# A hybrid encoder layer on eight cores: modulation units moved into the attention steps, and a projection that sums both halves in one bank

## Chip, cores and metric

The kernel runs as one program on the eight cores of one Trainium2 chip; each core computes its own eight columns of a 64-column token grid, and no data passes between cores. The metric is the device time of the slowest core in microseconds (us). A span is the time from the first to the last instruction of one core in a profiled execution.

## The reference, cut to what matters

One encoder layer for a prompt of 512 tokens and a sample of 1024 tokens, width 1024, all in float32:

```python
mod = (silu(c) @ w_ada + b_ada)[:, None, :]
shift1, scale1, gate1, shift2, scale2, gate2 = split(mod, 6)
h = rmsnorm(x, g_attn) * (1 + scale1) + shift1
u, q, k, v = split(h @ w_in, ...)                 # 512 columns each
q, k = rmsnorm(q, g_q), rmsnorm(k, g_k)           # per head of 64
f_out = fourier_mix(u, w_fmix)                    # 2-D DFT, then a map per channel group
a_out = neighbourhood_attention(q, k, v, rpb)     # window 8 x 16 on the token grid
mix = concat([rmsnorm(f_out, g_fout), rmsnorm(a_out, g_aout)]) @ w_o
x = x + gate1 * mix
h2 = rmsnorm(x, g_ffn) * (1 + scale2) + shift2
return x + gate2 * ((silu(h2 @ w_gate) * (h2 @ w_up)) @ w_down)
```

## The kernel before

Activations lie with channels on the 128 partitions and the core's 192 own tokens (`OWN`) along the free dimension; for the keys and values a core holds 576 tokens (`KEYS`). Precision is kept by splitting each operand in a rounded high part and a residue: a product is high x high, high x low and low x high.

**Weights** come as 90 units of 512 KB (128 x 1024): units 0 to 3 the keys, then values and queries in turn (4 to 11), 12 to 15 the Fourier input (`UU`), 16 to 23 the output projection (`UO`), from 24 (`UG`) gate and up, then down. SyncE (the queue `sp`) asks for them in an order written out by hand, and waits in that order for the buffer of each: `slot_of` names the buffer, `before_of` the unit that was in it, and the semaphore `w_used` counts the units that TensorE has finished. ScalarE rounds each unit to its high part (`hi_w`), VectorE or, for the units in `LO_BY_POOL`, GpSimd makes the residue (`lo_w`). Buffers 5 to 7 lie where the Fourier input `hf` was, buffers 8 and 9 where the modulation's ring is, buffer 10 behind the attention's tiles.

**Modulation units.** `w_ada` comes in 24 units of 1 MB, in three groups of eight; group 0 gives shift1 and scale1, group 1 gate1 and shift2, group 2 scale2 and gate2. A unit is eight matmuls on TensorE (`ada_unit`). After a group, ScalarE copies the row out of its bank (`copy_mod`), TensorE turns it onto the partitions (`turn_mod`), VectorE adds the bias (`mods`). From unit 10 on the units share a ring of two buffers, so unit a is asked for when unit a - 2 has been used. Before the change two units follow each of the four key steps (8 to 15) and two each of the four value steps (16 to 23).

**Attention** is twelve steps in software pipeline (`STEPS`; per pair of heads two steps for the sample and one for the prompt). At step s TensorE makes the scores of s + 1, transposes the probabilities of s - 2 and multiplies those of s - 3 with the values; VectorE adds the bias and normalises, ScalarE does the exponential and the copies out of the banks. The four Fourier units (`fourier_u`), their maps (`fourier_map`) and the first halves of the projection (`out_mix(o, 0)`, the Fourier channels) are put between these as fillers. TensorE runs all this strictly in the written order.

**Projection.** For each of eight blocks o of output channels, `out_mix(o, 0)` multiplies the Fourier channels and `out_mix(o, 1)` the attention channels, each into a bank of its own, since each half has its own norm. VectorE adds the low parts, multiplies both halves with their reciprocal roots (`r_mix`), adds the halves, applies the gate, and makes the residues of the feed-forward input (`lo_h2`); it also makes the residue of one weight unit per block. The first gate/up pair follows tile by tile as its inputs come, then 21 pairs and the down projection.

Of the kernel before, what the change touches and what calls it, by code (L numbers as in the profile page):

```python
# [24 lines left out]
KT = D // 128  # L25
# [30 lines left out]
LO_BY_POOL = tuple(range(UU + FT, UO + 4)) + tuple(range(UG + 7, UD, 4))  # L56
# [67 lines left out]
def split_until(n):  # L124

    if n < UV[0]:
        return n + 5
    if n < UU:
        return max(n + 4, UV[0] + 4)
    if n < UG:  # L130
        return (21, 22, 23, 24, 25, 26, 27, 28)[n - UO]
    return min(n + 7, UNITS)


def layer(nc, x_tok, xt_own, w_ada, vec_t, weights, w_fmix, dft_c, tab_s, tab_p, bias_s, bias_p, mask_s, mask_p, y_t):
    ctx = ExitStack()
    with ctx:
# [5 lines left out]
        def at(name, shape, dt=F32, off=None):  # L143
# [72 lines left out]
        r_mix, sqx, r2 = at("r_mix", [128, 2, OWN], off=NORMS), at("sqx", [128, 2, OWN]), at("r2", [128, OWN])  # L216
# [13 lines left out]
        o_part, o_sum = (a[:, :, :, 0:OWN] for a in (gu_tmp, gu))  # L230
# [36 lines left out]
        f_summed, f_copied, f_squared = sem("f_summed"), sem("f_copied"), sem("f_squared")  # L267
        mix_summed, mix_rooted, mix_rstd = (sem(n) for n in ("mix_summed", "mix_rooted", "mix_rstd"))
        mix_hi_ready = sem("fourier_hi_ready"), sem("attention_hi_ready")
        mix_ready = sem("fourier_ready"), sem("attention_ready")  # L270
        o_half, o_added, o_scaled, o_summed, x1_ready, x1_squared, x1_summed, x1_rooted, x1_rstd = (
            sem(n) for n in ("o_half", "o_added", "o_scaled", "o_summed", "x1_ready", "x1_squared", "x1_summed", "x1_rooted",
                             "x1_rstd"))
# [17 lines left out]
        Q_BANK = (6, 4, 6, 4)  # L291
# [4 lines left out]
        G_BANK = (4, 2, 0, 6)  # L296
        D_BANK = (0, 1, 6, 7, 4, 5, 2, 3)
# [51 lines left out]

        DOWN_LATE, DOWN_AFTER = FF - 1, 36  # L350
# [6 lines left out]
        U_AT = {0: 0, 2: 1, 4: 2, 6: 3}  # L357
        SPLIT_AT = {0: 15, 2: 17, 4: 18, 6: 20}
        F_AT = {7: (0, 1), 8: (2, 3)}

        with nc.Block() as block:
            @block.sync
            def _(sp):
# [12 lines left out]
                def load_w(n):  # L376
# [3 lines left out]
                    after(sp, w_used, before_of(n) + 1 if before_of(n) >= 0 else UO if n >= UO else 0)  # L380
# [31 lines left out]

                for a in ADA_STEP[UK + 1]:
                    load_ada(a)
# [1031 lines left out]
```

## Time and profile before

| | |
|---|---|
| median of three runs | 396.06 us (394.82 to 397.62) |
| the profiled execution | 394.39 us; its slowest core spans 392.6 us, the other cores from 385.3 |
| TensorE busy | 363.9 us, 93% of the span |
| VectorE, ScalarE, GpSimd busy | 255.1, 212.9, 66.5 us |
| transfers | 84.63 MB, 216 GB/s on average |

Busy time of TensorE includes the modelled ends of its pipelined matmuls, so two rows of it can overlap; the distance between the starts of rows is the better price. In groups by line the columns are: line, engine, operation, tiles and shapes with the count, then busy us and mean ns of one, then idle time of the engine before them and what ended it.

### The profile page before, as it was taken

How to read it: one execution, taken by the hardware profiler on the slowest of the kernel's cores; microseconds unless marked ns; L12 is line 12 of the kernel's file. 1: busy time of each engine (PE TensorE's matmuls, PEld its weight loads, DVE VectorE, ACT ScalarE, POOL GpSimd, SP SyncE). 2: the span in 40 equal slices, each digit the busy share in tenths (PEclk: the TensorE clock that was granted, in tenths of full speed). 3: DMA queues.
4: the chain of work that ended last, by engine and by line, in shares of the span. 5: the costliest groups of instructions: out<-in, count | busy, mean ns of one | idle time of the engine just before them, and what ended most of it. 6: DMA issues, size and time to landing. Idle time of an engine off the chain costs nothing.

```text
span 392.6 us, 6158 instructions; the slowest of 8 cores (385.3 to 392.6 us)
## 1 busy us (share of the span) xinstructions
PE 363.9 (93%) x2404; PEld 321.8 (82%) x2404; DVE 255.1 (65%) x465; ACT 212.9 (54%) x406; POOL 66.5 (17%) x54
## 2 busy tenths in 40 slices
PE   0997989998999997999999969999999999999996
PEld 0994668777777564698879759999999999999996
DVE  2844318517775341484346998999999877599622
ACT  4844449723422214466776666966777776485400
POOL 0000000392000206413400001522223322000000
PEclk9999999999999999899999988999999999999999
DMA  7989995998778899222444642787777777739500
GB/s 182 358 253 308 336 333 178 278 340 262 241 245 235 288 322 350 108 74 87 133 190 132 212 141 97 222 225 227 234 230 218 232 227 231 225 114 355 166 12 20
DMA packets 21053, 84.63 MB, mean 216 GB/s; under 512 B 2448, under 2 KB 4128, under 8 KB 17824
## 3 DMA queue, kind: packets, MB, share of 16 engines
q1 hardware_dynamic: 20688, 81.98, 66.2%
q0 software_dynamic: 336, 2.26, 1.7%
q8 instruction: 19, 0.31, 0.3%
q14 instruction: 10, 0.08, 0.1%
HBM read 83.44 MB, written 0.79 MB: 215 GB/s over the span
## 4 chain that ended last, share of the span: by engine, by line
PE 65%; DMA 23%; DVE 6%; ACT 3%; SPq 2%; issue 1%; DVEq 0%; ACTq 0%
PE bank L1106 27%; DMA ada<-in_w_ada 22%; PE bank L1108 11%; PE bank L1030 4%; PE bank L1196 4%; PE bank L1003 3%; PE bank L1183 2%; PE bank L1098 2%; PE bank L1156 2%; PE bank L1224 2%; PE bank L1105 1%; DVE w_lo L715 1%; ACT m L522 1%; DMA vec<-in_vec_t 1%; PE bank L1209 1%
## 5 line engine op out<-in xcount | busy, mean ns | idle before, releaser
L1106 PE MATMUL bank<-h,w_hi 128*128 128x388 f32 (+1 forms) x384 | 113.7, 367 | 0.0
L715 DVE TENSOR_TENSOR w_lo<-w_raw,w_hi 128x1024 fp32r<-128x1024 f32 x76 | 90.4, 1219 | 24.6 <-ACT w_hi L469 24.6
L469 ACT ACTIVATE w_hi<-w_raw 128x1024 fp32r<-128x1024 f32 x90 | 90.9, 1048 | 12.2 <-DMA w_raw<-in_weights 12.1
L1108 PE MATMUL bank<-h,w_lo 128*128 128x194 f32 (+1 forms) x336 | 85.8, 255 | 0.0
L1106 PEld LDWEIGHTS bank<-h,w_hi 128*128 128x128 f32 x384 | 70.8, 193 | 0.8 <-issue 0.8
L1108 PEld LDWEIGHTS bank<-h,w_lo 128*128 128x128 f32 x336 | 65.6, 195 | 0.0
L462 POOL TENSOR_TENSOR w_lo<-w_raw,w_hi 128x1024 fp32r<-128x1024 f32 x14 | 37.6, 2693 | 128.0 <-ACT w_hi L469 128.0
L1106 PE MATMUL bank<-act_hl,w_hi 128*128 128x384 f32 x176 | 50.0, 358 | 0.0
L1108 PE MATMUL bank<-act_hl,w_lo 128*128 128x192 f32 x168 | 42.1, 250 | 0.0
L1003 PE MATMUL bank<-ada,silu_pad 128*32 128x512 f32 x192 | 25.6, 621 | 8.6 <-DMA ada<-in_w_ada 7.6
L1106 PEld LDWEIGHTS bank<-act_hl,w_hi 128*128 128x128 f32 x176 | 32.5, 188 | 0.0
L1108 PEld LDWEIGHTS bank<-act_hl,w_lo 128*128 128x128 f32 x168 | 32.1, 191 | 0.0
L1030 PE MATMUL bank<-ts_hi,x_hi 128*128 128x256 f32 x64 | 18.2, 306 | 12.4 <-DVE ts_hi L760 9.6
L441 POOL TENSOR_SCALAR hf<-hf,coef 128x256 f32<-128x256 f32 (+1 forms) x16 | 14.5, 922 | 73.5 <-DVE hf L347 73.5
L684 ACT ACTIVATE gu_tmp<-bank 128x388 f32<-128x388 f32 x22 | 10.9, 494 | 29.6 <-PE bank L1106 29.5
L1156 PE MATMUL bank<-w_hi,h 128*128 128x512 f32 (+1 forms) x80 | 25.1, 395 | 0.0
L1030 PEld LDWEIGHTS bank<-ts_hi,x_hi 128*128 128x128 f32 x64 | 12.5, 208 | 14.4 <-DVE ts_hi L760 9.6
L1098 PE MATMUL bank<-h,w_hi 128*128 128x288 f32 x128 | 22.8, 300 | 0.3 <-DVE h L801 0.2
L1098 PEld LDWEIGHTS bank<-h,w_hi 128*128 128x128 f32 x128 | 18.6, 189 | 3.2 <-issue 2.1
L1003 PEld LDWEIGHTS bank<-ada,silu_pad 128*32 128x32 f32 x192 | 4.3, 109 | 20.8 <-DMA ada<-in_w_ada 14.2
L1106 PE MATMUL bank<-mix_hl,w_hi 128*128 128x384 f32 x64 | 19.9, 369 | 0.3
L830 DVE RECIPROCAL rq<-rq 128x192 f32<-128x192 f32 x4 | 5.4, 1351 | 21.5 <-ACT rq L553 21.5
(161 smaller groups left out, 670.4 us busy)
## 6 DMA issues: line engine op xcount, KB each, us to landing
w_raw<-in_weights SPq DMA_DIRECT2D x90, 512.0 KB, 4.8
ada<-in_w_ada SPq DMA_DIRECT2D x24, 1024.0 KB, 11.1
x_raw<-in_x_tok SPq DMA_DIRECT2D x12, 512.0 KB, 11.0
nb_s<-in_bias_s POOLq DMA_DIRECT2D x1, 1536.0 KB, 15.3
ts_raw<-in_tab_s SPq DMA_DIRECT2D x1, 768.0 KB, 9.7
own<-in_xt_own SPq DMA_DIRECT2D x1, 768.0 KB, 12.0
y_t<-y SPq DMA_DIRECT2D x8, 96.0 KB, 2.6
nb_p<-in_bias_p POOLq DMA_DIRECT2D x1, 384.0 KB, 17.3
```

The lines of the kernel that those rows point to most:

```text
L441: pool.tensor_scalar(hf[:, k, :, c], hf[:, k, :, c], scalar_of(coef1, k, r), None, ALU.mult).then_inc(hf_scaled, 1)
L462: pool.tensor_tensor(w_lo[s][:], w_raw[s][:], w_hi[s][:].bitcast(F32), ALU.subtract).then_inc(w_ready["pool"], 1)
L469: act.activation(w_hi[s][:], w_raw[s][:], ACT.Copy).then_inc(w_hi_ready, 1)
L684: act.activation(gu_tmp[:, j % 2], bank[:, b:b + 2, MOVE:2 * MOVE], ACT.Copy).then_inc(gu_halved, 1)
L715: dve.tensor_tensor(w_lo[s][:], w_raw[s][:], w_hi[s][:].bitcast(F32), ALU.subtract).then_inc(w_ready["dve"], 1)
L1003: last = pe.matmul(bank[PAD * q:PAD * q + PAD, ADA_BANK[g]], silu_pad[:, k], ada[a][:, 512 * q:512 * q + 512], start=k == 0, stop=k == KT - 1)
L1030: last = pe.matmul(bank[:, k // 2, 256 * (k % 2):256 * (k % 2) + 256], x[X_BUF[t]][:, 128 * k:128 * k + 128], table[:, t], start=t == 0 an ...
L1098: last = pe.matmul(bank[:, K_BANK[j] + c, 0:KC], a[:, k], h[:, k, i, KC * c:KC * c + KC], start=k == 0 and a is hi and i == 0, stop=k == K ...
L1106: last = pe.matmul(out[:, 0:2 * n], w[0], both, start=start, stop=stop)
L1108: last = pe.matmul(out[:, 0:n], w[1], hi, start=False, stop=False)
L1156: last = pe.matmul(out, h[:, 2 * i + k, a, c], b[:, k], start=i == 0 and k == 0 and e == 0, stop=i == FT - 1 and k == 1 and e == 2)
L1196: last = pe.matmul(bank[:, U_BANK, 0:2 * OWN], a[:, k], b[:, k].rearrange("p c n -> p (c n)"), start=k == 0 and e == 0, stop=k == KT - 1 a ...
```

## The change

- Modulation units: one instead of two after each key and value step (8 to 15, groups 0 and 1 end there), and group 2 (units 16 to 23) inside the attention steps 1, 3, 5, 6, 7, 8, 9 and 10 (`ADA_TURN`). SyncE asks for each of them behind a named weight unit (`ADA_WITH`). Group 1 is turned at step 0, group 2 at step 12.
- Fillers: each Fourier unit is cut in two halves, one per step, in steps 0 to 7; the maps come at steps 3, 5, 7 and 9 through one bank; three first halves of the projection at steps 12 to 14 and two more behind the attention (`AHEAD` = 5 in all). The attention products use one bank instead of two.
- Weight splits: units 15 to 24 are split during the attention, all their residues on VectorE; GpSimd keeps only feed-forward units. In the projection four residues remain on VectorE (`SPLIT_O`).
- Projection: both halves of a block go into one bank. The attention half is scaled ahead with the ratio of the two norms and its gain, then rounded and split; the sum of both is scaled once with the Fourier norm.
- The masks and biases of the attention are asked for by GpSimd's queue after unit 11 instead of unit 19.
- Bank numbers change in places.

```diff
-LO_BY_POOL = tuple(range(UU + FT, UO + 4)) + tuple(range(UG + 7, UD, 4))
+LO_BY_POOL = tuple(range(UG + 7, UD, 4))
...
-        S_BANK, T_BANK, U_BANK, AV_BANK = (0, 1), (2, 3), 5, (6, 4)
-        F_BANK, MIX_SUM = (7, 5), (7, 6)
-        O_BANK, X1_SUM = (2, 0, 4), 6
+        S_BANK, T_BANK, U_BANK, AV_BANK, F_BANK = (0, 1), (2, 3), 5, 6, 4
+        MIX_SUM = F_BANK, AV_BANK
+        O_BANK, X1_SUM = (5, 0, 1, 2, 3, 7, 4, 6), 5
...
-        ADA_STEP = {UK + j: (ADA_GROUP + 2 * j, ADA_GROUP + 2 * j + 1) for j in range(FT)}
-        ADA_STEP |= {UV[j]: (2 * ADA_GROUP + 2 * j, 2 * ADA_GROUP + 2 * j + 1) for j in range(FT)}
+        ADA_STEP = {UK + j: ADA_GROUP + j for j in range(FT)} | {UV[j]: ADA_GROUP + FT + j for j in range(FT)}
+        ADA_WITH = {7: (12,), 8: (13,), 9: (14,), 11: (15,), 13: (16,), 15: (17,), 17: (18,), 18: (19,), 19: (20,), 20: (21,),
+                    21: (22,), 22: (23,)}
...
+        SPLIT_O = {1: 26, 4: 27, 6: 28, 7: 29}
...
-        U_AT = {0: 0, 2: 1, 4: 2, 6: 3}
-        SPLIT_AT = {0: 15, 2: 17, 4: 18, 6: 20}
-        F_AT = {7: (0, 1), 8: (2, 3)}
+        U_AT = {2 * g + half: (g, half) for g in range(FT) for half in range(2)}
+        F_AT = {2 * g + 3: g for g in range(FT)}
+        ADA_TURN = {1: 16, 3: 17, 5: 18, 6: 19, 7: 20, 8: 21, 9: 22, 10: 23}
+        SPLIT_AT = {1: 15, 2: 16, 4: 17, 5: 18, 7: 19, 8: 20, 9: 21, 10: 22, 11: 23, 13: 24}
+        OUT_AT = {12: 0, 13: 1, 14: 2}
+        AHEAD = 5
...
-                    after(sp, w_used, before_of(n) + 1 if before_of(n) >= 0 else UO if n >= UO else 0)
-                    if slots[slot_of(n)] in (ADA, ADA + 8192) and n < UG + RING_FF:
+                    if before_of(n) >= 0:
+                        sp.wait_ge(w_used, before_of(n) + 1)
+                    elif slot_of(n) in (8, 9):
                         sp.wait_ge(ada_used, ADA_UNITS)
-                    if slot_of(n) == RING_FF - 1 and n < UG + RING_FF:
+                    elif slot_of(n) == 10:
                         sp.wait_ge(mix_summed, 2)
+                    elif n >= UO:
+                        sp.wait_ge(w_used, UO)
...
+                for n in range(RING, UNITS):
                     load_w(n)
+                    for a in ADA_WITH.get(n, ()):
+                        load_ada(a)
...
                 for s in range(STEPS + 3):                       # ScalarE
...
+                    if s in U_AT and U_AT[s][1] == 0 and U_AT[s][0]:
+                        take_u(U_AT[s][0] - 1)
+                    if s == 2 * FT:
+                        take_u(FT - 1)
+                    if s in F_AT:
+                        hi_fourier_mix(F_AT[s])
+                    if s == 11:
+                        copy_mod(2)
+                    if s == STEPS:
+                        root_mix(0)
+                    if s in SPLIT_AT:
+                        hi_until(SPLIT_AT[s] + 1)
                 root_mix(1)
+                for i in range(FT):
+                    hi_attention_mix(i)
+                hi_until(26)
...
+                dve.wait_ge(mix_rooted, 2)                       # VectorE, after the steps
+                dve.reciprocal(r_mix[:, 1], r_mix[:, 1]).then_inc(mix_rstd, 1)
+                dve.wait_ge(mix_rstd, 2)
+                dve.tensor_tensor(r_mix[:, 1], r_mix[:, 1], r_mix[:, 0], ALU.mult).then_inc(mix_ratio, 1)
+                dve.wait_ge(mix_ratio, 1)
+                for k in range(FT, KT):
+                    dve.scalar_tensor_tensor(mix[:, k], mix[:, k], vec[:, V_GF + k:V_GF + k + 1], r_mix[:, 1], ALU.mult, ALU.mult
+                                             ).then_inc(mix_normed, 1)
+                for i in range(FT):
+                    lo_attention_mix(i)
...
                 for o in range(KT):                              # VectorE, projection
-                    lo_until(split_until(UO + o))
-                    b, i = O_BANK[o % len(O_BANK)], o % 2
+                    i = o % 2
                     dve.wait_ge(o_half, o + 1)
-                    dve.tensor_tensor(o_sum[:, i], bank[:, b:b + 2, 0:OWN], o_part[:, i], ALU.add).then_inc(o_added, 1)
+                    dve.tensor_tensor(o_sum[:, i], bank[:, O_BANK[o], 0:OWN], o_tmp[:, i], ALU.add).then_inc(o_added, 1)
+                    if o:
+                        lo_h2(o - 1, 0)
...
-                    dve.tensor_tensor(o_sum[:, i], o_sum[:, i], r_mix[:], ALU.mult).then_inc(o_scaled, 1)
+                    dve.tensor_tensor(o_sum[:, i], o_sum[:, i], r_mix[:, 2], ALU.mult).then_inc(o_scaled, 1)
...
-                    dve.tensor_tensor(o_tmp[:, i], o_sum[:, i, 0], o_sum[:, i, 1], ALU.add).then_inc(o_summed, 1)
...
+                    if o in SPLIT_O:
+                        lo_until(SPLIT_O[o])
...
+                    if s in F_AT:                                # TensorE, steps, behind attend(s - 3)
+                        fourier_map(F_AT[s])
+                    if s in ADA_TURN:
+                        ada_unit(ADA_TURN[s])
+                    if s in U_AT:
+                        fourier_u(*U_AT[s])
+                    if s == 12:
+                        turn_mod(2)
+                    if s == 11:
+                        pe.wait_ge(mix_ready[0], FT)
+                        mix_sums(0, f_squared)
+                    if s in OUT_AT:
+                        pe.wait_ge(s_biased, STEPS)
+                        out_mix(OUT_AT[s], 0)
...
+                mix_sums(1, a_squared)
                 pe.wait_ge(pt_ready, STEPS)
+                for o in range(len(OUT_AT), AHEAD):
+                    out_mix(o, 0)
+                pe.wait_ge(mod_ready, 12)
+                pe.wait_ge(mix_rooted, 2)
```

The four comments that name an engine are added here. On VectorE the third query is now normalised behind the addition of the fourth, ahead of the attention's first bias.

## Rows read from the trace of the kernel before

**Rows 1.** Head of the page.

```profile
span 392.6 us, 6158 instructions; the slowest of 8 cores (385.3 to 392.6 us)
```

**Rows 2.** TensorE's groups by line, key and value steps, 75.7 to 162.7 us.

```profile
L1003 PE MATMUL bank<-ada,silu_pad 128*32 128x512 f32 x128 | 17.3, 631 | 6.5 <-DMA ada<-in_w_ada 6.5
...
L1011 PE MATMUL bank<-pick,mrow 128*128 128x8 f32 x8 | 1.0, 246 | 0.0
```

**Rows 3.** Stretches: length, busy us (instructions) per engine, TensorE's granted clock, DMA share, GB/s.

```profile
106.40:162.70 56.30, 51.85 (x283) 35.26 (x283) 24.43 (x31) 14.89 (x25) 12.35 (x16) 0.97 0.81 264
157.40:160.80 3.40, 3.32 (x13) 1.66 (x14) 0.00 (x0) 0.41 (x2) 3.40 (x5) 0.50 0.26 106
162.70:209.40 46.70, 46.70 (x276) 40.09 (x275) 24.38 (x73) 33.77 (x92) 9.53 (x4) 1.00 0.32 113
189.60:193.00 3.40, 3.40 (x25) 2.84 (x23) 2.29 (x5) 2.80 (x10) 2.56 (x2) 1.00 0.26 65
193.00:201.50 8.50, 8.50 (x53) 6.76 (x51) 5.08 (x21) 7.07 (x27) 0.00 (x0) 1.00 0.93 345
195.00:200.00 5.00, 5.00 (x32) 4.09 (x31) 3.01 (x11) 4.82 (x17) 0.00 (x0) 1.00 1.02 388
232.50:239.30 6.80, 5.63 (x21) 5.63 (x21) 6.73 (x17) 3.11 (x8) 0.00 (x0) 0.50 0.06 22
```

**Rows 4.** Timeline of TensorE, attention's end and second gate/up pair.

```profile
207.01 0.44 PE L1106 MATMUL bank<-mix_hl,w_hi 128*128 128x384 f32 x1
...
208.26 1.46 PE L1236 MATMUL bank<-sq_mix,ones_all 128*128 128x192 f32 x8
...
241.85 0.48 PE L1106 MATMUL bank<-h,w_hi 128*128 128x388 f32 x1
```

**Rows 5.** VectorE's groups by line, projection, 213.6 to 240.5 us.

```profile
L715 DVE TENSOR_TENSOR w_lo<-w_raw,w_hi 128x1024 fp32r<-128x1024 f32 x8 | 9.7, 1213 | 0.0
L920 DVE SCALAR_TENSOR_TENSOR h<-own,coef,h 128x128 fp32r<-128x128 f32 (+1 forms) x16 | 5.0, 315 | 0.3 <-ACT h L660 0.3
L933 DVE TENSOR_TENSOR gu<-gu,r_mix 128x384 f32<-128x384 f32 x8 | 4.5, 556 | 0.1
L928 DVE TENSOR_TENSOR gu<-bank,gu_tmp 128x384 f32<-128x384 f32 x8 | 4.4, 553 | 0.0
L944 DVE SCALAR_TENSOR_TENSOR own<-o_tmp,mod,own 128x128 f32<-128x128 f32 (+1 forms) x16 | 4.4, 316 | 0.3
L941 DVE TENSOR_TENSOR o_tmp<-gu 128x192 f32<-128x192 f32 x8 | 2.8, 356 | 0.0
```

**Rows 6.** Chain of waits: start us, us on the chain, what.

```profile
106.52 1.85 PE bank L1003 x16
...
177.60 4.16 PE bank L1196 x24
...
181.98 0.80 PE bank L1224 x6
182.78 0.84 PE bank L1183 x2
183.62 0.33 PE bank L1209 x3
...
191.25 1.30 PE bank L1260 x8
```

**Rows 7.** Timeline of VectorE, at the attention's start and end.

```profile
165.12 2.36 DVE L715 TENSOR_TENSOR w_lo<-w_raw,w_hi 128x1024 fp32r<-128x1024 f32 x2 [1.38 <-ACT w_hi L469]
167.40 0.55 DVE L886 CUSTOM_DVE_ANT_0 p<-bank,nb_s 128x384 f32<-128x384 f32 x1
...
210.09 2.56 DVE L878 RECIPROCAL r_mix<-r_mix 128x192 f32<-128x192 f32 x2 [1.31 <-ACT r_mix L597]
```

**Rows 8.** Timeline of ScalarE, copies out of the banks in one step.

```profile
181.80 0.49 ACT L616 ACTIVATE ut<-bank 128x384 f32<-128x384 f32 x1 [1.79 <-PE bank L1196]
...
182.82 0.27 ACT L641 ACTIVATE mix<-bank 64x128 f32<-64x128 f32 x1 [0.21 <-PE bank L1224]
```

More of the change, by code:

```diff
@@ L636, in _ @@
                         j, i, n = key_parts(w)
[L637 removed]
+                        part = bank[:, AV_BANK, 0:128]
                         act.wait_ge(a_summed, w + 1)
@@ L902, in _ @@
-                lo_mix(KT - 1)
-                rstd_mix(0)
-                rstd_mix(1)
-                def gated(o, b, gate, base, out, half_done, done):
-                    for i in range(2):
-                        if i:
-                            dve.wait_ge(half_done, 2 * o + 2)
-                        for r, c in PARTS:
-                            part = bank[:, b, OWN * i + c.start:OWN * i + c.stop]
-                            dve.scalar_tensor_tensor((out[:, o] if i else o_tmp[:, o % 2])[:, c], part, mod_of(gate, o, r),
-                                                     (o_tmp[:, o % 2] if i else base[:, o])[:, c], ALU.mult, ALU.add
-                                                     ).then_inc(done if i else half_done, 1)
+                    if s - 1 in SPLIT_AT:
+                        lo_until(SPLIT_AT[s - 1] + 1)
@@ new lines, in _, with gated_half @@
+                for i in range(FT):
+                    lo_attention_mix(i)
+                def gated_half(o, i, b, gate, base, out, half_done, done):
+                    if i:
+                        dve.wait_ge(half_done, 2 * o + 2)
+                    for r, c in PARTS:
+                        part = bank[:, b, OWN * i + c.start:OWN * i + c.stop]
+                        dve.scalar_tensor_tensor((out[:, o] if i else o_tmp[:, o % 2])[:, c], part, mod_of(gate, o, r),
+                                                 (o_tmp[:, o % 2] if i else base[:, o])[:, c], ALU.mult, ALU.add
+                                                 ).then_inc(done if i else half_done, 1)
@@ L987, in _ @@
                     dve.wait_ge(*down_done(o))
-                    gated(o, D_BANK[o], GATE2, own, y, y_half, y_ready)
+                    for i in range(2):
+                        gated_half(o, i, D_BANK[o], GATE2, own, y, y_half, y_ready)
             @block.tensor
@@ L1254, in fourier_map @@
                     if g == 0:
[L1255 to L1258 removed]
+                        pe.wait_ge(mod_ready, 8)
+                    pe.wait_ge(u_ready, g + 1)
+                    after(pe, f_squared, g)
+                    after(pe, mix_ready[0], g)
                     for c in range(2):
[L1260 removed]
+                        last = pe.matmul(bank[:, F_BANK, 0:OWN], maps[:, c, g], ut[:, g, c], start=c == 0, stop=c == 1)
                     last.then_inc(f_summed, 1)
```

220 lines of the change are left out of this document (90 added, 130 removed).

## The prediction

> **What bounds the kernel now.** I read the page's slices first, then TensorE's groups by line, then stretches of the span, then the chain of waits, and last the timelines where two stages meet. The slowest core spans 392.6 us [rows 1]; its execution took 394.39 us and the median of the three runs is 396.06. About 1% (4 us) is what a measurement of this kernel can tell from no change.
>
> Three stages matter.
>
> Key and value steps (75.7 to 162.7 us). TensorE does sixteen modulation units there (eight matmuls each, 128 in the row) and waits 6.5 us for their weights [rows 2]. The reader is to see that only this line waits: the stage is TensorE's work plus those transfers. After the last waits the clock stands at half, 1.2 of 2.4 GHz, for 3.4 us [rows 3].
>
> Attention (162.7 to 209.4). TensorE is busy 46.70 of 46.70 us while the transfers run at 113 GB/s [rows 3]. It has no idle time to fill: whatever moves here lengthens the stage by its full duration. Room there is only in the transfers.
>
> Projection (209.4 to 241.85, where the second gate/up pair starts [rows 4]). VectorE does 30.8 us of work in 26.9 us of overlapping instructions [rows 5], so a block of eight costs 3.4 us; TensorE waits for it.
>
> From 241.85 on TensorE runs without a break. The change swaps only bank numbers there, with the same pairing, so I take that part as unchanged.
>
> **Part one: key and value steps.** Eight units leave. Two cost 1.85 us [rows 6], so 0.93 each and 7.4 us in all, on TensorE's path. The 6.5 us of waits go too: a value step then needs one unit and two weights, 2.1 MB in some 10.6 us, or 198 GB/s, where the stretch carries 264 GB/s now [rows 3], and each unit is asked for one or two steps before its use. Without the waits the half clock goes: 3.4 us at half did 1.7 us of work. The turning of group 1 (eight small matmuls, 1.0 us busy [rows 2], 0.8 by their overlap) moves to attention. About 0.4 us comes back, as the shorter fill after the fourth key step shows the wait for the third key's root. Sum: 7.4 + 6.5 + 1.7 + 0.8 - 0.4 = 16.0 us earlier. The attention masks and biases, loaded by GpSimd's queue, are asked for after unit 11 instead of unit 19; they meet weights and units there, but are needed some 40 us later. I cost that at nothing; if the cover were gone the first bias of the attention would wait.
>
> **Part two: attention.** Work that arrives: eight units, 7.4 us; one turning, 0.8; a third first half of a projection block in the stretch, 1.2 us (207.01 to 208.26 in [rows 4]). That is 9.4 us, all on the path.
>
> Order costs more. At the start VectorE now normalises the third query after adding the fourth, so its two weight residues (2.3 us) and the first bias (165.12, 167.40 in [rows 7]) come about 1.2 us later, while TensorE has only half a Fourier unit (2.1 us, half of 4.16 in [rows 6]) to do ahead of the third scores instead of a whole one. I work out a 1.6 us wait. One step later the second Fourier unit needs the bank of the first. Its copy (0.49) now stands on ScalarE behind the probabilities of that step, with VectorE still busy on the last query: 1.6 us. At step 4 the same copy stands behind the attention copy (0.27 + 0.49 [rows 8]) and the signals, 0.9 us; at step 6 a unit lies between and hides it. Sum 4.1 us. No row shows these waits; they lie between 0 (if VectorE runs ahead) and 4.1, and I take the upper end because each follows from the written order.
>
> The largest item is the queue of SyncE. Unit 21 is issued behind weight 20, unit 22 behind 21, unit 23 behind 22. Weights 20 to 23 go where the Fourier input lay, so weight 20 waits until the last Fourier unit is done, in step 7; unit 21 is due in step 8. Call that moment T; by the prices below, the units and the waits it is some 41 us after the attention starts (nine scores 6.3, eight halves 16.7, five units 4.7, six transposes 2.0, five attends 4.0, three maps 2.0, sums and turning 1.2, waits 4.1). From T the queue must bring weights 20 to 22 and three units, 4.72 MB. The same release shows now at 189.6: 65 GB/s for 3.4 us (0.22 MB), then 345 GB/s for 8.5 us, at best 388 over 5 us [rows 3]. So unit 21 lands near T + 7.3, unit 22 near T + 11.7, unit 23 between T + 15.0 (388) and T + 16.4 (345); I take 15.7. TensorE's own work to there is short: score 0.84 (half of that for the prompt), transpose 0.33, attend 0.80, the map 0.65 (half of 1.30) [rows 6]. Step 8 takes 1.97, step 9 2.62, step 10 1.55, with two units between them, so TensorE stands at the last unit at T + 8.0. The wait is 7.7 us, spread over the three steps. Behind the waiting unit stand, on TensorE, the next scores and transposes, so VectorE and ScalarE stop as well; ScalarE's splits of weights 20 to 22 wait for the same burst but end before the units do. Bounds 7.0 to 8.4, and zero if the queue is not what I think.
>
> Moving GpSimd's four residues and six others to VectorE (1.2 us each) costs nothing: VectorE has 24.4 us of work in the 46.7 us [rows 3], and the stage gets longer.
>
> Sum of part two: 9.4 + 4.1 + 7.7 = 21.2 us longer.
>
> **Part three: projection.** With one bank per block, the ratio of the two norms must be in the attention half before its product. After the second norm's sum come root 0.4, reciprocal 1.28 (half of 2.56 [rows 7]), product 0.36, four scalings and four residues, so the first attention half starts 4.2 us after the sum and its block is copied at 6.0. Meanwhile TensorE has two first halves (2.3 us) and waits 1.9. From there VectorE sets the pace. A block loses the weight residue (1.21), the second half of two operations (0.55 to 0.36 each) and one addition (0.36) [rows 5]: what stays is 0.36 + 0.36 + 0.63 + 0.63 = 1.98 us of busy time; by the present overlap (26.9 of 30.8) 1.73, and I take 1.7. Four residues remain, 1.15 each, three of them with 0.25 us more for ScalarE's half. Eight blocks: 13.6 + 4.6 + 0.7 = 18.9. The last block's residues, one gate/up tile and one sum add 1.4, and the second pair starts 6.0 + 18.9 + 1.4 = 26.3 us after the sum, where it takes 32.4 now (209.4 to 241.85). Gain 6.1; bounds 3.9 (blocks at their busy 1.98) and 6.8 (ScalarE's halves in time).
>
> **The sum.** -16.0 + 21.2 - 6.1 = -0.9 us. The clock adds something: now it falls to half at 232.5 for 6.8 us [rows 3], mostly hidden since VectorE paces that part. After the change TensorE waits at steps 8 to 10 (its half clock hides behind the next unit), at the reciprocal, and between the last tiles of the first gate/up pair, where a fall would be seen. One fall costs at most 3.4 us (half of 6.8); I put 0.8 for one chance in four. Total -0.1, so 394.3 for the profiled execution. The median stands 1.7 above that execution; the same change on it gives 396.0, my forecast.
>
> **The rivals.**
> The burst is hidden. If units 21 to 23 reach TensorE in time, 7.7 us go: 388.3. For it: the transfers are nearly idle in this stage. Against it: the queue's order. Chance 0.12.
>
> The three waits of order do not occur, because VectorE and ScalarE stand ahead of TensorE: 4.1 us less, 391.9. For it: VectorE is idle half the stage. Against it: at its beginning it is not. Chance 0.16.
>
> Slower, the clock. The stretch at 232.5 shows half speed after a single wait of TensorE, that at 157.4 after two short ones [rows 3]. If the waits of steps 8 to 10 and the one before the gate/up pair each leave a fall of 6.8 us on work that nothing hides, two falls cost 6.8 instead of 0.8: 402. The Trainium skill (TensorE: Matmul & The Clock Gate, section HAM oscillation) says that waits for transfers between groups of matmuls throttle TensorE again, and that it pays the transition every time; by that rule the three waits of this change are worse than their length, and the trace agrees for the two stretches named. It decides whether the clock is still low after unit 23 is used, when nothing waits for transfers any more. Chance 0.20.
>
> It does not do what it says: the key and value steps still wait for transfers (6.5 us stay): 402.5. The rate needed, 198 GB/s, speaks against it. Chance 0.04.
>
> **How the numbers follow.** My forecast, 396 with its own range 392.1 to 400, has 0.48. Faster by over 1%: 0.12 + 0.16 = 0.28. Slower: 0.20 + 0.04 = 0.24. The range reaches from the hidden burst, 388, to the clock, 402.
>
> **What would show it.** Key and value steps: no wait for a unit's weights, and the first scores near 146.7 us. Attention: TensorE idle for some 5 us before unit 21 and again before 22 and 23, released by their transfers, with over 340 GB/s in that stretch; its end near 215. Projection: blocks on VectorE at about 1.7 us without a residue, a wait at the reciprocal, the second gate/up pair 26 us after the second norm's sum. The forecast is wrong if unit 21 is there when TensorE comes to it, if the clock stays at half past the tenth step, or if the projection's blocks do not get shorter.

## Result and profile after

The changed kernel takes 400.77 us (median of 4 runs, 399.54 to 402.83), the kernel before beside it 395.57 (394.82 to 397.62): a ratio of 1.0128, with a 95% interval of 1.0099 to 1.0157. It is slower by 1.3%, where I forecast 396 us and no change, in a range of 392.1 to 400. In some executions, of the kernel before too, the cores of one die show a lower clock and the time is some per cent longer: such runs are left out of all ratios and intervals, but not of the medians of times.

The profiled execution is the longest of the four, 402.83 us. Its head, the page's first line, answers to [rows 1]; another core is the slowest now, core 0, and the core that was the slowest before (3) spans 393.6.

```profile
span 400.8 us, 6143 instructions; the slowest of 8 cores (391.4 to 400.8 us)
```

Three stages, cut at TensorE's first scores and at the end of the second norm's sum (from the timelines of the eight cores; us):

| stage | slowest core, before and after | change | mean of 8 cores | predicted |
|---|---|---|---|---|
| up to the first scores | 162.7, 146.9 | -15.8 | 159.0 to 146.7: -12.3 | -16.0 |
| scores to second norm's sum | 46.7, 77.3 | +30.6 | 47.2 to 72.6: +25.4 | +21.2 |
| from there to the end | 183.2, 176.6 | -6.6 | 183.0 to 176.4: -6.6 | -6.1 |

The reader is to see that the first and the last part came close to the forecast and the middle one did not. The stretches of core 0 answer to [rows 3] (columns as there: busy us of TensorE, its weight loads, VectorE, ScalarE, GpSimd, then clock, transfers' busy share, GB/s):

```profile
106.40:146.90 40.50, 40.50 (x215) 30.19 (x214) 26.68 (x25) 11.85 (x21) 13.00 (x12) 1.00 0.80 246
146.90:188.40 41.50, 37.89 (x221) 28.40 (x221) 23.00 (x59) 21.90 (x53) 0.00 (x0) 1.00 0.41 152
188.40:192.00 3.60, 1.78 (x10) 1.15 (x9) 0.96 (x4) 1.78 (x5) 0.00 (x0) 1.00 0.35 79
192.00:197.00 5.00, 0.00 (x0) 0.00 (x0) 1.23 (x1) 1.65 (x3) 0.00 (x0) 0.54 1.01 292
197.00:203.00 6.00, 5.35 (x20) 2.48 (x20) 0.99 (x4) 0.49 (x1) 0.00 (x0) 0.53 1.02 299
203.00:209.00 6.00, 3.74 (x27) 2.02 (x30) 3.68 (x9) 4.53 (x12) 0.00 (x0) 1.00 0.77 283
209.00:216.00 7.00, 7.00 (x30) 5.32 (x23) 1.66 (x4) 3.32 (x7) 0.00 (x0) 0.53 0.43 152
216.00:224.00 8.00, 8.00 (x54) 7.22 (x54) 3.14 (x7) 4.54 (x10) 0.00 (x0) 0.98 0.00 0
```

At 188.4 the last Fourier unit is done (the moment T of the prediction). From 192 to 206 the transfers run almost without a pause, and from 192 to 209 TensorE does 9.1 us of work in 17.

TensorE's waits on core 0 from 146 to 225 us (in total, times, longest):

```profile
PE bank L1022 <- DMA ada<-in_w_ada: 10.0, 3, 7.5
PE bank L1213 <- ACT ut L606: 2.1, 2, 1.1
PE bank L1199 <- DVE p_stat L901: 1.3, 1, 1.3
```

In the key and value steps, 76 to 146.9 us, the only entry is 0.4 us of issue; the 6.5 us of [rows 2] are gone. The three late units on TensorE's timeline, then SyncE's queue at the same time (L381 asks for a unit, L395 for a weight):

```profile
197.65 1.93 PE L1022 MATMUL bank<-ada,silu_pad 128*32 128x512 f32 x8 [7.47 <-DMA ada<-in_w_ada]
203.78 1.06 PE L1022 MATMUL bank<-ada,silu_pad 128*32 128x512 f32 x8
208.66 1.23 PE L1022 MATMUL bank<-ada,silu_pad 128*32 128x512 f32 x8 [2.26 <-DMA ada<-in_w_ada]
```

```profile
188.60 0.33 SPq L395 DMA_DIRECT2D w_raw<-in_weights  x1
188.97 0.43 SPq L381 DMA_DIRECT2D ada<-in_w_ada  x1
189.45 0.43 SPq L395 DMA_DIRECT2D w_raw<-in_weights  x1
189.92 1.87 SPq L381 DMA_DIRECT2D ada<-in_w_ada  x1
191.84 0.48 SPq L395 DMA_DIRECT2D w_raw<-in_weights  x1
199.64 0.33 SPq L381 DMA_DIRECT2D ada<-in_w_ada  x1
200.01 38.80 SPq L395 DMA_DIRECT2D w_raw<-in_weights  x10
```

Weight 20, unit 21, weight 21, unit 22, weight 22 are asked for at T, unit 23 only at 199.64, when unit 21 (197.65 + 1.93) has freed the buffer that both share, and weight 23 right behind it, the first of the ten in the last line. I had not seen that wait. The transfers do not run dry meanwhile (share 1.02 from 197 to 203); whether unit 23 would have landed earlier without it, no run shows. But weight 23 now moves beside unit 23. In the 20.1 us between the last Fourier unit and unit 23 (188.57 to 208.66) core 0 moves 5.2 MB, at 259 GB/s; I had counted 4.72. The other cores move 5.0 to 5.2.

The projection, on core 3. VectorE's groups from 221 to 241.5 us answer to [rows 5]: each addition and scaling costs 0.35 us instead of 0.55, the last addition is gone, and four weight residues remain of eight. The second fence has the reciprocal and what follows it, which answers to [rows 7], and TensorE's wait behind it (in the prediction 1.9 us).

```profile
L727 DVE TENSOR_TENSOR w_lo<-w_raw,w_hi 128x1024 fp32r<-128x1024 f32 x4 | 4.9, 1223 | 0.3 <-ACT w_hi L475 0.3
L943 DVE SCALAR_TENSOR_TENSOR h<-own,coef,h 128x128 fp32r<-128x128 f32 (+1 forms) x15 | 4.8, 317 | 0.8 <-ACT h L673 0.8
L954 DVE TENSOR_TENSOR gu<-gu,r_mix 128x192 f32<-128x192 f32 x8 | 2.8, 354 | 0.0
L950 DVE TENSOR_TENSOR gu<-bank,o_tmp 128x192 f32<-128x192 f32 x8 | 2.8, 352 | 1.3 <-ACT o_tmp L680 1.3
```

```profile
218.21 1.35 DVE L920 RECIPROCAL r_mix<-r_mix 128x192 f32<-128x192 f32 x1 [2.46 <-ACT r_mix L601]
...
221.31 1.16 DVE L892 TENSOR_TENSOR mix_hl<-mix,mix_hl 128x192 fp32r<-128x192 f32 x4
```

```profile
221.81 0.41 PE L1125 MATMUL bank<-mix_hl,w_hi 128*128 128x384 f32 x1 [1.82 <-DVE mix_hl L892]
```

From the sum's end (217.4) to the second gate/up pair (242.9) that core takes 25.5 us; before it took 32.4.

### The profile page after: what moved, and what is told of

Same layout as the page of the kernel before. It is cut to its first block, busy times and chain, and to the rows that moved or that the text cites. A ratio compares the mean times of both kernels' runs of the same rounds, so it can differ in the third digit from the quotient of the medians.

```text
span 400.8 us, 6143 instructions; the slowest of 8 cores (391.4 to 400.8 us)
## 1 busy us (share of the span) xinstructions
PE 366.1 (91%) x2404; PEld 323.4 (81%) x2404; DVE 247.5 (62%) x466; ACT 211.2 (53%) x402; POOL 57.7 (14%) x50
## 4 chain that ended last, share of the span: by engine, by line
PE 77%; DMA 13%; DVE 4%; ACT 3%; SPq 1%; issue 1%; DVEq 0%
PE bank L1125 31%; PE bank L1127 12%; DMA ada<-in_w_ada 10%; PE bank L1173 7%; PE bank L1117 6%; PE bank L1022 5%; PE bank L1213 3%; DMA x_raw<-in_x_tok 3%; PE bank L1049 2%; PE bank L1072 2%; PE bank L1124 2%; ACT m L528 1%; PE bank L1253 1%; PE bank L1099 1%; PE bank L1241 1%
## 5 line engine op out<-in xcount | busy, mean ns | idle before, releaser
L727 DVE TENSOR_TENSOR w_lo<-w_raw,w_hi 128x1024 fp32r<-128x1024 f32 x80 | 97.0, 1241 | 31.4 <-ACT w_hi L475 31.3
L1125 PE MATMUL bank<-h,w_hi 128*128 128x388 f32 (+1 forms) x384 | 111.3, 361 | 0.0
L1127 PE MATMUL bank<-h,w_lo 128*128 128x194 f32 (+1 forms) x336 | 84.6, 252 | 0.0
L1125 PEld LDWEIGHTS bank<-h,w_hi 128*128 128x128 f32 x384 | 69.1, 189 | 0.8 <-issue 0.8
L1127 PEld LDWEIGHTS bank<-h,w_lo 128*128 128x128 f32 x336 | 64.1, 191 | 0.0
L468 POOL TENSOR_TENSOR w_lo<-w_raw,w_hi 128x1024 fp32r<-128x1024 f32 x10 | 26.0, 2602 | 176.3 <-ACT w_hi L475 176.3
L1022 PE MATMUL bank<-ada,silu_pad 128*32 128x512 f32 x192 | 26.3, 626 | 11.3 <-DMA ada<-in_w_ada 11.3
L989 DVE TENSOR_TENSOR gu<-bank,gu_tmp 128x388 f32<-128x388 f32 x22 | 12.3, 561 | 19.7 <-ACT gu_tmp L696 19.6
L1117 PEld LDWEIGHTS bank<-h,w_hi 128*128 128x128 f32 x128 | 18.7, 189 | 3.2 <-issue 2.9
L497 ACT ACTIVATE x_hi<-x_raw 128x1024 fp32r<-128x1024 f32 x11 | 11.6, 1055 | 14.9 <-DMA x_raw<-in_x_tok 14.9
## 6 DMA issues: line engine op xcount, KB each, us to landing
nb_s<-in_bias_s POOLq DMA_DIRECT2D x1, 1536.0 KB, 12.3
own<-in_xt_own SPq DMA_DIRECT2D x1, 768.0 KB, 12.4
```

Source lines behind the costliest of these rows:

```text
L468: pool.tensor_tensor(w_lo[s][:], w_raw[s][:], w_hi[s][:].bitcast(F32), ALU.subtract).then_inc(w_ready["pool"], 1)
L727: dve.tensor_tensor(w_lo[s][:], w_raw[s][:], w_hi[s][:].bitcast(F32), ALU.subtract).then_inc(w_ready["dve"], 1)
L989: dve.tensor_tensor(gu[:, j % 2], bank[:, b:b + 2, 0:MOVE], gu_tmp[:, j % 2], ALU.add).then_inc(gu_added, 1)
L1022: last = pe.matmul(bank[PAD * q:PAD * q + PAD, ADA_BANK[g]], silu_pad[:, k], ada[a][:, 512 * q:512 * q + 512], start=k == 0, stop=k == KT - 1)
L1117: last = pe.matmul(bank[:, K_BANK[j] + c, 0:KC], a[:, k], h[:, k, i, KC * c:KC * c + KC], start=k == 0 and a is hi and i == 0, stop=k == K ...
L1125: last = pe.matmul(out[:, 0:2 * n], w[0], both, start=start, stop=stop)
```

## The experiments

The theory after this reading: the late units 21 to 23 set the end of the attention, by SyncE's order. Rivals: the clock; ScalarE, whose splits of weights 20 to 23 (steps 8 to 11) wait for the same release and stand ahead of the attention's copies; or the sheer work moved into the attention. All ratios are to the kernel before in the same job, with 95% intervals.

**The order alone.**

```diff
-        ADA_WITH = {7: (12,), 8: (13,), 9: (14,), 11: (15,), 13: (16,), 15: (17,), 17: (18,), 18: (19,), 19: (20,), 20: (21,),
-                    21: (22,), 22: (23,)}
+        ADA_WITH = {7: (12,), 8: (13,), 9: (14,), 11: (15,), 13: (16,), 15: (17,), 17: (18,), 18: (19,), 19: (20, 21, 22),
+                    20: (23,)}
```

> The changed kernel with SyncE's order alone edited: units 21 and 22 are asked for behind unit 20, ahead of weight 20, and unit 23 behind weight 20. TensorE's order is untouched. Theory of the queue (units 21 to 23 are late because they stand behind weights that wait for the last Fourier unit, and all cores then draw 4.7 MB at once): units 21 and 22 are there when TensorE comes to them, unit 23 lands about when TensorE reaches it (T + 8 to T + 10), so the 16 to 20 us between the last Fourier unit and unit 23 become 8 to 10, and the clock does not fall there. About 8 to 11 us less than the changed kernel: 389 to 393. Theory of the work (the stage is longer because eight units, a turning and the waits of order stand on TensorE): 1 us or less changes, 400. Theory of the clock alone (the waits are cheap, the half clock behind them costs the time): the waits stay, 398 to 400.

397.88 us, 1.0045 (1.0020 to 1.0071), where I expected 389 to 393. Unit 23 starts 10 to 11 us after T instead of 16 to 20, so the order is a cause. But less comes back than the late units cost: TensorE now waits for ScalarE's attention copy, as on core 1 (146 to 226 us), where ScalarE itself waits 5.7 us for two of the weights it has to split:

```profile
PE bank L1022 <- DMA ada<-in_w_ada: 3.2, 2, 2.1
PE bank L1246 <- ACT mix L642: 2.1, 1, 2.1
...
PE bank L1241 <- ACT mix L642: 1.1, 1, 1.1
```

**The clock alone.** The order as in the changed kernel; TensorE does extra matmuls, whose results nobody reads, ahead of the three units.

```diff
+        WARM = {8: 4, 9: 2, 10: 2}
...
+                        if s in WARM:
+                            pe.wait_ge(u_ready, FT)
+                            for i in range(WARM[s]):
+                                pe.matmul(bank[:, U_BANK, 0:KEYS_S], ident[:], kt[:, 0, 0:KEYS_S], start=True, stop=True)
```

> The changed kernel with extra matmuls into an idle bank ahead of units 21, 22 and 23 (four, two and two, 0.8 us each by the price of a score), so that TensorE works while it would wait for those units; nothing reads what they make. The transfers' order is untouched, so unit 23 comes as late as before. Theory of the queue, with the clock as a second cost: unit 23 still 16 to 20 us behind the last Fourier unit, but TensorE runs at 2.4 GHz behind it; from unit 23 to the second norm's sum 12.5 us on every core instead of 15.7 on the slowest, so 1 to 3 us less than the changed kernel: 398 to 400. Theory of the clock alone: the waits' cost vanishes, 393 to 396. If the half clock is hidden on all cores that matter: no change or up to 1 us more.

401.11 us, 1.0124 (1.0074 to 1.0175). Five of the eight cores show no half clock in the 190s any more, and from unit 23 to the second norm's sum every core takes 12.3 to 12.4 us (core 0 of the changed kernel: 15.5). The time stays, where I had given 398 to 400 to the queue with the clock as a second cost. So the clock isn't what holds the time: unit 23 comes as late as before, 16 to 21 us after T. On the slowest core, 3, it is 21, so what the clock gives back behind unit 23 is lost there to a longer burst.

**The units back in the key and value steps,** the rest of the change kept; turnings, bank and queue order of the units as before, and GpSimd's asking for the masks too (the diff shows the placing only).

```diff
-        ADA_STEP = {UK + j: ADA_GROUP + j for j in range(FT)} | {UV[j]: ADA_GROUP + FT + j for j in range(FT)}
+        ADA_STEP = {UK + j: (ADA_GROUP + 2 * j, ADA_GROUP + 2 * j + 1) for j in range(FT)} | {
+            UV[j]: (2 * ADA_GROUP + 2 * j, 2 * ADA_GROUP + 2 * j + 1) for j in range(FT)}
...
-        ADA_TURN = {1: 16, 3: 17, 5: 18, 6: 19, 7: 20, 8: 21, 9: 22, 10: 23}
+        ADA_TURN = {}
```

> The changed kernel with the modulation put back where it was: two units after each key and value step, their order in the queue, the turnings and the asking for the biases as in the kernel before; the halved Fourier units, the splits, the five first halves and the projection on one bank per block stay. By my sum the first stage loses its 16.0 us again, the attention loses 8.2 (units, turning) and the 7.7 to 12 of the burst, and the projection keeps its 6: against the kernel before +1.2 - 1.2 (a block moved from behind the attention), +4 (waits of order), -6 (projection), so about 393.5, 2 us under the kernel before. If the modulation's move were not what costs the time (theory of the fillers: halved Fourier units and more splits make the attention longer), this kernel would be as slow as the changed one, 399 to 401.

406.08 us, 1.0236 (1.0162 to 1.0309): a miss, as I expected 393.5. The attention without any unit in it takes 56 to 63 us, 10 to 16 more than before, so moving the units is not the whole loss: the rival named in the expectation, the halved Fourier units and the splits, has a part in it. ScalarE's timeline on core 2 shows a split that waits for its weight. Of TensorE's waits there (146 to 226 us), L1244 is for the copy behind that split, L1216 for the copies of the Fourier units (4.3 us, in the changed kernel 2.1); the wait for a unit lies in the value steps, before the first scores at 164.6:

```profile
209.84 1.06 ACT L475 ACTIVATE w_hi<-w_raw 128x1024 fp32r<-128x1024 f32 x1 [2.73 <-DMA w_raw<-in_weights]
```

```profile
PE bank L1216 <- ACT ut L608: 4.3, 3, 2.5
PE bank L1022 <- DMA ada<-in_w_ada: 3.3, 1, 3.3
PE bank L1244 <- ACT mix L644: 3.1, 1, 3.1
...
```

So the splits became the second suspect.

**The units spread,** one in each of the steps 1 to 8, and asked for earlier.

```diff
-        ADA_WITH = {7: (12,), 8: (13,), 9: (14,), 11: (15,), 13: (16,), 15: (17,), 17: (18,), 18: (19,), 19: (20,), 20: (21,),
-                    21: (22,), 22: (23,)}
+        ADA_WITH = {7: (12,), 8: (13,), 9: (14,), 11: (15,), 13: (16,), 15: (17,), 16: (18,), 17: (19,),
+                    18: (20, 21, 22), 19: (23,)}
...
-        ADA_TURN = {1: 16, 3: 17, 5: 18, 6: 19, 7: 20, 8: 21, 9: 22, 10: 23}
+        ADA_TURN = {1: 16, 2: 17, 3: 18, 4: 19, 5: 20, 6: 21, 7: 22, 8: 23}
```

> The changed kernel with the eight late units at steps 1 to 8, one each, and each asked for as soon as its ring buffer is free, none behind a weight that waits for the last Fourier unit. Theory of the queue: no unit is waited for in the attention, TensorE's stage is its work and the waits of order (which shrink by up to 1.8 us, as a unit now stands ahead of the second and third Fourier unit's bank): 8 us less on the fastest cores, 12 to 15 us on the slowest, 386 to 390. Theory of the work: 398 to 400. If transfers in the early attention are slowed by something else, waits for units 18 to 20 appear and the gain is half of that.

395.91 us, 0.9985 (0.9962 to 1.0009), above my 386 to 390. Cores 0 and 4 span 383.5 and 384.2, cores 1, 2, 5 and 6 over 390. TensorE's waits on core 1 from 146 to 225 us: one for unit 20, which stands behind weight 18, and one for the copy behind a split. The second fence is that split on ScalarE, the third the same core from 197 to 204 us, clock 0.69:

```profile
PE bank L1241 <- ACT mix L642: 3.0, 1, 3.0
PE bank L1022 <- DMA ada<-in_w_ada: 2.3, 1, 2.3
...
```

```profile
197.26 1.06 ACT L475 ACTIVATE w_hi<-w_raw 128x1024 fp32r<-128x1024 f32 x1 [3.58 <-DMA w_raw<-in_weights]
```

```profile
197.00:204.00 7.00, 4.02 (x14) 2.90 (x15) 5.27 (x12) 6.67 (x17) 0.00 (x0) 0.69 0.78 306
```

**Later splits.** The same edit was made in four kernels: the changed one, the one with the units back, the one with the better order, and the spread one.

```diff
-        SPLIT_AT = {1: 15, 2: 16, 4: 17, 5: 18, 7: 19, 8: 20, 9: 21, 10: 22, 11: 23, 13: 24}
+        SPLIT_AT = {1: 15, 2: 16, 4: 17, 5: 18, 7: 19, 9: 20, 10: 21, 11: 22, 12: 23, 13: 24}
```

> The changed kernel, with only VectorE's and ScalarE's splitting of weights 20 to 23 put one attention step later (steps 9 to 12 in place of 8 to 11). Theory: in the changed kernel the units 21 to 23 arrive last and set the end of these steps, and the splits wait behind them; so unit 23 still starts 16 to 20 us after the last Fourier unit and the time stays at 400 (399 to 402). Rival: the splits, which stand ahead of the attention's copies on ScalarE, set the end themselves; then 4 us or more come off (396 or less).

> The placing of the units as in the kernel before (two a step in the key and value steps), the rest of the change kept, and the splits of weights 20 to 23 one step later than in the changed kernel. The same kernel with the splits at steps 8 to 11 took 406.1. Theory (ScalarE's splits wait for weights that can only be asked for when the last Fourier unit is done, and the attention's copies stand behind them): 3 to 7 us less, 399 to 403, and no wait of ScalarE over 1 us for the weights 20 to 23. Rival (the longer chain of order in the new attention steps, or the clock, makes the loss): 405 to 407.

> The changed kernel with its units where they are, but with both the other order in SyncE's queue (units 20, 21 and 22 behind weight 19, unit 23 behind weight 20) and the splits of weights 20 to 23 one step later. The order alone took 397.9 against 395.8 of the kernel before, the later splits alone 401.2 against 396.3. Theory (two causes that hide each other, so that one taken away shows the other): together they give far more than the 3.4 us and the 0 us that they gave singly: 388 to 392. Rival (they add up, and the rest of the gain of the spread kernel comes from the moved units): 396 to 399.

> The spread units (395.9) with the later splits alone; unit 20 stays behind weight 18 in the queue. Theory (two causes with prices of their own): the splits' 3.0 us wait and the half clock behind it go, while four or so cores still wait 2.3 us or more for unit 20 near 176 us, some with half clock after it, so the slowest cores lose 3 to 5 us: 390.5 to 393.5. Rival A (the splits are all of it): 387 to 389. Rival B (they are nothing without the order): 395 or more.

In the changed kernel: 401.23 us, 1.0141 (1.0091 to 1.0192), nothing, as expected; the units come last there. With the units back: 400.1 and 400.9 us, about 5 less than without the edit; these are two runs only, so there is no interval. ScalarE's longest wait for these weights on core 1 is 0.5 us now. Yet that kernel is still about 1.2% slower than the one before: its attention takes 56 to 60 us, and TensorE waits 4.3 us there, in three waits on every core, for the copies of the Fourier units. So these waits of order are a further cause; no run takes them away alone. A unit placed ahead of such a wait hides it: without a unit in the attention there are three of them, in the changed kernel two, with a unit in each of the steps 1 to 8 none. The prediction let whatever moves into the attention lengthen it by its full duration. Here core 3, at full clock, takes 56.2 us without the units, and the spread kernel with both edits (below) 61.1 on six of its cores with them: 4.9 more, where the sum adds 8.2 for the units and a turning.

With the better order: 395.43 us, 0.9970 (0.9942 to 0.9997). I expected 388 to 392, so the theory missed in size. In kind it holds: the splits alone gave nothing, and behind the better order they give 0.7%. A core such as 2 still waits 4.1 us for units 20 and 23, which are asked for too late at that place of use. With the units spread: 391.18 us, 0.9879 (0.9837 to 0.9920), where the wait for unit 20 is left (core 2, 2.5 us).

**The queue's order with the spread units,** without and with the later splits: unit 20 ahead of weight 18, units 21 and 22 behind it.

```diff
-        ADA_WITH = {7: (12,), 8: (13,), 9: (14,), 11: (15,), 13: (16,), 15: (17,), 16: (18,), 17: (19,),
-                    18: (20, 21, 22), 19: (23,)}
+        ADA_WITH = {7: (12,), 8: (13,), 9: (14,), 11: (15,), 13: (16,), 15: (17,), 16: (18,), 17: (19, 20),
+                    18: (21, 22), 19: (23,)}
```

> The spread units with the better order alone (unit 20 ahead of weight 18, unit 23 ahead of all of weights 20 to 23); the splits stay at steps 8 to 11. Theory: no core waits for unit 20; the splits still stand in front of the attention's copies at steps 8 to 11, and where TensorE waits for them by 2 us or more the clock falls, as on the cores 3 and 7 of the spread kernel, whose spans were 386.8 and 388.1: so 388.5 to 391. Rival A (the order is all of it): 387 to 388.3, with no wait for the attention's copies over 1 us. Rival B (it is nothing without the splits): 394 or more.

> The units of the third group at steps 1 to 8, their transfers asked for three to four steps earlier, so that unit 23 stands ahead of the weights 20 to 23 in the queue and unit 20 ahead of weight 18, and the splits of weights 20 to 23 one step later. Theory (two causes: transfers of the units behind the last Fourier unit, and splits of ScalarE behind weights that can't have come): neither is left, TensorE waits under 2 us for units on every core, the stretch from the last Fourier unit to the second norm's sum loses 8 to 10 us against the changed kernel, and the time is 387 to 391, faster than the kernel before by 1 to 2.5%. Rival (the clock or the sheer work in the attention sets it): 394 or more, with half clock for 7 us or more on most cores in the stretch from 170 to 205 us.

Order alone 392.69 us, 0.9912 (0.9879 to 0.9946): above my 388.5 to 391, since the copies behind the splits cost core 2 1.8 and 1.1 us, with half clock for 6.8 us behind the first. The "2 us or more" of my expectation does not come out of the traces: in the spread kernel TensorE waits 1.2 and 1.1 us for these copies on the cores 3 and 7, and the clock falls; on core 6 it waits 1.4 and 1.1, and there it does not. Both edits: 387.79 us, 0.9802 (0.9758 to 0.9847), as expected. On its slowest core, 0, no wait for a unit is left from 100 to 237 us:

```profile
PE bank L1246 <- ACT mix L642: 1.8, 1, 1.8
PE bank L1125 <- DVE mix_hl L892: 1.8, 1, 1.8
PE bank L1199 <- DVE p_stat L901: 1.3, 1, 1.3
...
```

Side by side, as ratios to the kernel before in the same job (the better order is another list in each row, as shown above):

| units | neither | later splits | better order | both |
|---|---|---|---|---|
| as changed | 1.0128 | 1.0141 | 1.0045 | 0.9970 |
| at steps 1 to 8 | 0.9985 | 0.9879 | 0.9912 | 0.9802 |

With the units spread, the splits are worth 1.1% by themselves, the order 0.7%, both together 1.8%: there they add up. With the units as changed the splits are worth nothing by themselves, the order 0.8%, both together 1.6%.

**Three smaller edits on the best of these.**

> The spread units with late splits, and besides VectorE normalises the third query before it adds the fourth, as in the kernel before. My price for that order in the prediction was 1.2 us of VectorE's time and a 1.6 us wait of TensorE at the first scores. If the wait is on the path, 1.0 to 1.6 us less than the same kernel without this edit; if the next step's work sets the end anyway, within 0.5 us of it.

```diff
-                    elif j < FT - 1:
+                    else:
...
-                    if j == FT - 1:
-                        norm_q(j - 1)
```

388.28 us, 0.9811 (0.9792 to 0.9831): no gain. The 1.3 us wait at the scores is gone, and on core 7 TensorE waits 1.1 us for ScalarE's squares of the query instead. The order of that work is not a price that can be taken back alone.

> The spread units with late splits (387.8), with unit 23 used at step 10 instead of step 8. On the slowest core of that kernel TensorE waited once, 1.8 us in step 10, for ScalarE's attention copy, and the clock stood at half for 3.4 us after it. If the unit (0.93 us) fills that gap, 1 to 2 us less on the cores that showed the fall (385 to 387); rival: ScalarE's row of splits sets that step, the wait stays behind the unit and the time is within 0.7 us of 387.8.

387.19 us, 0.9769 (0.9746 to 0.9791): 0.6 us less, within the 0.7 of the rival, and core 0 still waits 1.4 us for the copy. Core 4, which waits 0.2 us there and whose clock doesn't fall in these steps, spans 382.1. It is the fastest kernel of the study, though its interval overlaps that of the kernel it was made from, so the edit itself is not shown to gain. Core 4 from the first scores to the second norm's sum (columns as in [rows 3]):

```profile
145.70:205.80 60.10, 58.44 (x354) 43.31 (x354) 34.41 (x85) 37.40 (x91) 0.00 (x0) 1.00 0.61 209
```

> The spread units with the splits of weights 20 to 23 moved another step or so later (weight 20 at step 10, 21 at step 11, 22 and 23 at step 12). Theory: the weights have landed by step 9 in most cores, so another step gives little: 387 to 388.5, and two splits in one step may delay the scaling of the Fourier half of the mix. If ScalarE's wait for the weights was still on the path, 1 us or more comes off.

388.55 us, 0.9800 (0.9769 to 0.9831): nothing more comes from splitting later still.

## Why the prediction was wrong

**Part one was right.** First scores near 146.7 were forecast; the cores have them from 145.3 to 147.7, without a wait for units. But the 16.0 us hold for the slowest core of before; over all cores the gain is 12.3, because the others had waited less for their units (2.4 to 5.9 us from 50 to 163 us, core 3 7.6) or had begun the stage earlier. The change moved all eight cores to within 2.4 us of one time, and a gain worked out on the slowest core says little of the others, one of which can become the slowest.

**Part three was right:** 25.5 us measured, 26.3 forecast, with a wait of 1.8 us (1.9) behind the reciprocal.

**Part two failed, in its burst term.** The failed step is "unit 23 between T + 15.0 (388) and T + 16.4 (345)". Measured: T + 16.3 to T + 20.3 over the cores, and 20.3 on core 0, so 4.6 us more than the 15.7 that I took. Two things in it were wrong. The bytes: I counted three weights and three units, 4.72 MB, and left out weight 23, which is asked for right behind unit 23; core 0 moved 5.2. The rate: I took 345 to 388 GB/s from a stretch of before, and core 0 got 283 to 299. By these numbers I estimate 1.6 us for the bytes and 3 for the rate; no run parts the two. Of the signs, TensorE's waits for late units came in part (7.5 us before unit 21, none before 22, 2.3 before 23, on core 0), the 340 GB/s did not. Behind unit 23, core 0 loses another 3.1 us, at half clock (15.5 us to the end of the second norm's sum, 12.4 on the other cores), and all cores 1.2 us (11.2 forecast). With 0.5 us for T: 4.6 + 3.1 + 1.2 + 0.5 = 9.4, which is 30.6 less 21.2.

The work was mis-sized too, and luck hid it. T came 41.5 us after the first scores (forecast 41), but with waits of order of 3.4 us (4.1). The fastest kernel above, with no late unit, takes 60.1 us on core 4 from the first scores to the second norm's sum, where 46.7 + 9.4 + 4.1 = 60.2 was my sum without the burst. Yet its waits are 1.5 us, and TensorE is busy for 58.4 of the 60.1, 2.3 more than my 46.7 + 9.4. By the distances between starts the eight units take 8.1 us (7.4 in the sum) and the four maps, one at a time now, 3.3 (2.6 in pairs); the rest is spread over small items. The 1.2 us behind unit 23 are of that kind.

**The clock** I put at 0.8 us for one fall in four. Core 0 stands at half for 10.2 us at 192.4 and for 6.8 at 209.4 (mean 0.54 and 0.53 in the stretches above); the first hides in the wait, the second does not. So the sign that the clock stays at half past the tenth step came on that core, and is worth the 3.1 us. The rival that gave 402 has the sum nearly right by luck and the cause not: without the half clock after unit 23 the time was the same, 401.1. The Trainium skill (TensorE: Matmul & The Clock Gate, section HAM oscillation) counts a transition for each such wait. The trace agrees that they come: each of the eight cores shows a fall of 6.8 or 10.2 us that begins between 191.1 and 194.7, in the wait for unit 21; but seven of the eight lose nothing by it behind unit 23 (12.4 us).

**The splits.** That they "end before the units do" was true, and it made them free only in this kernel. My theory that the order alone would bring the forecast back missed it. They are the cover that the text should have priced: 0.7 to 1.1% once the units come earlier.

**The third scores:** I gave 1.6 us to the normalising order. It shows (1.3 us), but turning it back gave nothing. The two waits for Fourier copies came at 2.1 us in all (2.5).

## What to carry to other kernels

When a stage loses waits that differ from core to core, all cores can reach the next burst of transfers together: count every request that moves until the last one needed has landed, take the rate from a stretch as crowded as the one to come, and sum the time on the core that will come last. A transfer that waits for a release at the end of a stage drags all that stands behind it in its queue, and every engine that splits or copies in program order: ask for what is needed first ahead of what is released last, and put the splits where their weights can have landed. An edit that gives nothing alone may be hidden by another, so try the two together before dropping one.

## What was not expected of the hardware

The length of the burst on a core seems to go with its neighbour. In the changed kernel, the cores of the pairs 0-1, 2-3, 4-5 and 6-7 (neighbouring numbers taken as the pairs) reach T 0.6 to 1.9 us apart (each by its own record), and in each pair the later one has the longer burst, from T to unit 23:

| core | 0 | 1 | 2 | 3 | 4 | 5 | 6 | 7 |
|---|---|---|---|---|---|---|---|---|
| T | 188.2 | 186.3 | 188.4 | 187.8 | 189.5 | 188.6 | 189.5 | 187.7 |
| burst | 20.4 | 16.5 | 18.8 | 17.3 | 18.8 | 17.5 | 20.5 | 16.9 |

(T here is the start of the last Fourier matmul.) Over this kernel, the one with later splits and the one with extra matmuls, 24 bursts, the later core has the longer burst in 11 of 12 pairs, and the length correlates at 0.89 with how much later the core is than that neighbour. Pairings that keep no two neighbours together give -0.02 to 0.74, and how late a core is against the mean of all eight gives 0.73 already. Before, the cores of a pair reached that point 3.7 to 6.7 us apart. Core 1, the earlier, in steps of 2 us:

```profile
188.50:190.50 2.00, 0.00 (x0) 0.00 (x0) 0.30 (x1) 1.50 (x5) 0.00 (x0) 1.00 1.06 420
190.50:192.50 2.00, 0.00 (x0) 0.00 (x0) 1.23 (x1) 1.25 (x3) 0.00 (x0) 0.64 0.97 403
192.50:194.50 2.00, 1.71 (x8) 0.20 (x8) 0.00 (x0) 0.00 (x0) 0.00 (x0) 0.50 1.11 416
194.50:196.50 2.00, 2.00 (x8) 1.12 (x5) 0.00 (x0) 0.00 (x0) 0.00 (x0) 0.50 1.16 270
196.50:198.50 2.00, 2.00 (x11) 1.50 (x10) 1.06 (x4) 0.73 (x2) 0.00 (x0) 0.65 0.87 266
```

Its transfers stay busy throughout (0.87 to 1.16) while they move 416 and then 270 GB/s. The same shows on the earlier cores of the other pairs: 3, 5 and 7 move 405, 375 and 402 GB/s from 190 to 194, then 275, 279 and 324 in the next 4 us. From 194.5 to 198.5 core 0 moved 281 and core 1 268:

```profile
194.50:198.50 4.00, 0.85 (x4) 0.20 (x8) 1.09 (x1) 0.43 (x2) 0.00 (x0) 0.50 1.04 281
```

```profile
194.50:198.50 4.00, 4.00 (x17) 2.62 (x14) 1.06 (x4) 0.73 (x2) 0.00 (x0) 0.58 1.01 268
```

The Trainium skill (HBM Reference, section Specifications (TRN2)) says that the two cores of a pair share the bandwidth of one memory domain, about 358 GB/s for each when both stream. The direction agrees; the share is lower here, 268 to 281. This is read from the traces, not tried, and the cause stays open: no run held one core of a pair back, the kernels that shift T shift it for both, and the records of two cores have no common zero (by each core's own, core 0's first transfer of the burst comes at 190.7, and core 1 still moves 403 to 416 until 194.5).
